# Attention with the softmax division moved from the probabilities to the outputs

**Profile.** The page is one execution under the profiler, slowest core; times in us unless marked ns, Lnnn a source line. Parts: engine busy times, 40 slices in busy tenths (PEclk is TensorE's granted clock), DMA queues, the critical chain, the costliest instruction groups (busy, mean ns, idle before and its releaser), DMA issues. The chain is left out here.

```text
span 2884.2 us, 43051 instructions
## 1 busy us (share of the span) xinstructions
PE 2690.6 (93%) x16932; PEld 2090.1 (72%) x16932; DVE 1531.5 (53%) x2425; ACT 904.4 (31%) x1863; POOL 502.9 (17%) x580
## 2 busy tenths in 40 slices
PE   7998988999999999999999999999999789888886
PEld 5876755888778888888887887888887655555543
DVE  5647478766764887657666644554443621111113
ACT  3235168333102455443433432430030211111111
POOL 1013300000001333320300063431020211111112
PEclk9999999999999999999999999999999889999998
DMA  4121120333642355597754230002203699999997
GB/s 145 56 81 34 44 81 34 102 109 106 206 159 100 117 191 160 173 351 235 254 203 98 45 45 2 2 2 74 59 5 124 249 374 420 420 419 416 412 394 278
DMA packets 186618, 488.86 MB, mean 169 GB/s; under 512 B 20520, under 2 KB 66728, under 8 KB 160816
## 3 DMA queue, kind: packets, MB, share of 16 engines
q1 hardware_dynamic: 175328, 467.58, 45.4%
q0 software_dynamic: 10512, 16.80, 1.6%
q10 hardware_dynamic: 576, 1.70, 0.2%
HBM read 420.55 MB, written 86.05 MB: 176 GB/s over the span
## 5 line engine op out<-in xcount | busy, mean ns | idle before, releaser
L512 PE MATMUL banks<-split_weights,hT_upper 128*128 128x512 f32 x1504 | 469.6, 393 | 7.8 <-DVE hT_lower L139 4.4
L512 PEld LDWEIGHTS banks<-split_weights,hT_upper 128*128 128x128 f32 x1504 | 282.2, 189 | 68.5 <-issue 6.6
L512 PE MATMUL banks<-split_weights,hT_lower 128*128 128x512 f32 x752 | 295.0, 392 | 0.0
L4283 DVE COPY ex_y<-banks 128x512 f32<-128x512 f32 x36 | 24.9, 692 | 416.9 <-PE banks L4200 416.9
L2372 PE MATMUL banks<-uT_lower 128*128 128x512 f32 x912 | 210.8, 389 | 0.7 <-DVE hT_spare L2115 0.7
L529 PE MATMUL banks<-hT_upper,split_weights 128*128 128x512 f32 x656 | 205.7, 391 | 1.7 <-PEq L4422 1.4
L4171 PE MATMUL banks<-expert_inner,ex_xT 128*64 128x256 f32 (+1 forms) x1056 | 177.5, 399 | 26.2 <-DMA expert_inner<-in_w_up 11.7
L2372 PEld LDWEIGHTS banks<-uT_lower 128*128 128x128 f32 x912 | 170.9, 188 | 36.4 <-DVE hT_spare L2115 1.1
L2044 PE MATMUL banks<-hT_upper,split_weights 128*128 128x512 f32 x576 | 188.9, 389 | 0.0
L512 PEld LDWEIGHTS banks<-split_weights,hT_lower 128*128 128x128 f32 x752 | 142.0, 189 | 30.4
L139 DVE TENSOR_TENSOR split_weights<-raw_weights,split_weights 128x512 fp32r<-128x512 f32 (+1 forms) x112 | 157.7, 1408 | 3.3 <-ACT split_weights L2064 2.0
(11 more groups left out here) (623 smaller groups left out, 5598.8 us busy)
## 6 DMA issues: line engine op xcount, KB each, us to landing
expert_inner<-in_w_gate SPq DMA_DIRECT2D x33, 1024.0 KB, 18.7
expert_inner<-in_w_up SPq DMA_DIRECT2D x33, 1024.0 KB, 29.8
expert_inner<-in_w_down SPq DMA_DIRECT2D x32, 1024.0 KB, 28.4
raw_weights<-in_w_in SPq DMA_DIRECT2D x28, 1024.0 KB, 6.6
hT<-in_w_down SPq DMA_DIRECT2D x44, 512.0 KB, 5.0
u_sums<-ff_scratch SPq DMA_DIRECT2D x16, 1024.0 KB, 5.5
hT_spare<-u_sums SPq DMA_DIRECT2D x32, 512.0 KB, 4.3
raw_weights<-in_w_up SPq DMA_DIRECT2D x28, 512.0 KB, 4.9
```

Of the source, the lines that this page charges most:

```text
L512: last = pe.matmul(bank, acts[x][:, r * KT // 2 + k, m * P:(m + 1) * P].bitcast(F32R), w[y][:, k, :].bitcast(F32R), start=(r == 0 and k == ...
L4283: nc.vector.tensor_copy(y[:, q, BANK:D], c.bank(5)).then_inc(y_dve, 1)
```

**Old kernel.**

| | us |
|---|---|
| median of 3 runs | 2883.51 |
| lowest, highest | 2882.08, 2886.23 |
| span of the profiled execution | 2884.2 |
| PE busy | 2690.6 (93%) |
| DVE busy | 1531.5 (53%) |
| ACT busy | 904.4 (31%) |
| POOL busy | 502.9 (17%) |
| attention, first score to its last product | 375.2 to 513.0 |

**Task.**

```python
def neighbourhood_attention(q, k, v, rpb):
    ...
    def one_row(r):
        ...
        sc = (jnp.einsum('bchd,bicjhd->bhcij', q_row, k_win).astype(jnp.float32)
              + bias.astype(jnp.float32)[None])
        p = jax.nn.softmax(sc.reshape(bsz, nh, GRID_W, win_r * NA_WIN_COLS), axis=-1)
        p = p.reshape(sc.shape).astype(v.dtype)
        return jnp.einsum('bhcij,bicjhd->bchd', p, v_win)
    ...

def memory_cross_attention(q, mem_n, w_mem_kv, g_mem_q, g_mem_k):
    ...
    sc = jnp.einsum('bshd,bmhd->bhsm', q, k).astype(jnp.float32)
    p = jax.nn.softmax(sc, axis=-1).astype(v.dtype)
    return jnp.einsum('bhsm,bmhd->bshd', p, v).reshape(bsz, s, MEM_W)
```

**Modification.** The probabilities are no longer multiplied by the reciprocals. They are turned as the exponentials left them, values are summed with them, and take multiplies the output by the reciprocals. An output tile has channels on partitions and queries along the row, so the reciprocals must get into that form: GpSimd copies each of the round's 2 or 4 columns of reciprocals to as many columns as a head has channels (128 x 128, spread), TensorE transposes that into the free part of the round's output bank (turn_spread), and ScalarE (local rounds) or VectorE (memory rounds) copies it back to SBUF over spread (spread_copy). Besides, the turned banks with an odd number are copied to pT by VectorE in place of ScalarE.

```diff
@@
-        normed = c.sem(mem, "at_normed")
+        spread_ready = c.sem(mem, "at_rden_spread")
+        spread_turned = c.sem(mem, "at_rden_turned")
+        spread_back = [c.sem(mem, "at_rden_back_by_" + n) for n in ("act", "dve")]
...
+        def by_dve(u):
+            return units[u][0] == "mem"
...
         @block.gpsimd
...
+            for r, u in enumerate(rounds):
+                if u == last + 1:
+                    pl.wait_ge(biased, 2 * na_before(last) + lowest % 2 + 1)
+                    pl.wait_ge(c.raw_landed, 16 * (C_BRANCH + 1))
+                    take_upper(nc.gpsimd, c.parts(C_BRANCH)[0], c.raw[:, :, :]).then_inc(c.upper_done, 1)
+                pl.wait_ge(rden_ready, u + 1)
+                if r >= 2:
+                    pl.wait_ge(out_taken, r - 1)
+                first, wide = (u, MEM_HD) if units[u][0] == "mem" else (u - 1, NA_HD)
+                src = rden[:, first:u + 1, :].rearrange("p u j -> p (u j)")
+                nc.gpsimd.tensor_copy(spread[:, r % 2, :].rearrange("p (h d) -> p h d", d=wide),
+                                      src.unsqueeze(2).to_broadcast([P, P // wide, wide])).then_inc(spread_ready, 1)
 
         @block.tensor
...
             def turn(u):
-                pe.wait_ge(normed, u + 1)
+                pe.wait_ge(exp_done, u + 1)
                 for i in range(banks_before[u], banks_before[u + 1]):
                     if i >= NT:
-                        pe.wait_ge(copied, i - NT + 1)
+                        pe.wait_ge(copied[i % NT], i // NT)
...
+            def turn_spread(u):
...
+                pe.wait_ge(spread_ready, r + 1)
+                if r >= 2:
+                    pe.wait_ge(out_taken, r - 1)
+                nc.tensor.transpose(c.bank(out_bank(r))[:, P:2 * P], spread[:, r % 2, :], c.k["ident"][:, :]).then_inc(spread_turned, 1)
+
             def values(u):
...
-                pe.wait_ge(copied, banks_before[u + 1])
-                if r >= 2:
-                    pe.wait_ge(out_taken, r - 1)
+                pe.wait_ge(spread_back[by_dve(u)], backs_before(r, by_dve(u)) + 1)
+                wait_copied(pe, banks_before[u + 1])
...
                 if i + 1 < n:
                     score(i + 1)
+                if i >= 2:
+                    turn_spread(i - 2)
                 if 1 <= i <= n:
                     turn(i - 1)
...
         @block.vector
...
-                nc.vector.tensor_copy(dst, c.bank(out_bank(r), P)).then_inc(out_taken, 1)
+                nc.vector.tensor_tensor(dst, c.bank(out_bank(r))[:, 0:P], spread[:, r % 2, :], ALU.mult).then_inc(out_taken, 1)
 
             for i in range(n + 3):
                 if i < n:
                     maximum(i)
                 if 1 <= i <= n:
-                    normalise(i - 1)
+                    invert(i - 1)
+                if i >= 2:
+                    spread_copy(i - 2)
                 if i >= 3:
                     take(i - 3)
+                if 1 <= i <= n:
+                    copy(i - 1)
...
         @block.scalar
...
+            def spread_copy(u):
+                if u in rounds and not by_dve(u):
+                    r = rounds_before[u]
+                    act.wait_ge(spread_turned, r + 1)
+                    nc.scalar.activation(spread[:, r % 2, :], c.bank(out_bank(r))[:, P:2 * P], ACT.Copy).then_inc(spread_back[0], 1)
+
+            for i in range(n + 2):
                 if i < n:
                     exps(i)
-                if i:
+                if i >= 2:
+                    spread_copy(i - 2)
+                if 1 <= i <= n:
                     copies(i - 1)
```

More of the change, by code:

```diff
@@ L1250, in attention @@
         rden = c.sb(mem, "at_rden", [P, n, 2])
+        spread = c.sb(mem, "at_rden_by_channel", [P, 2, P])
         odd_there = c.sem(mem, "at_v_odd_there")
@@ L1272, in out_bank, with wait_copied, backs_before @@
             return 6 + r % 2
+        def wait_copied(eng, banks):
+            eng.wait_ge(copied[0], (banks + 1) // 2)
+            if banks > 1:
+                eng.wait_ge(copied[1], banks // 2)
+        def by_dve(u):
+            return units[u][0] == "mem"
+        def backs_before(r, who):
+            return sum(by_dve(u) == who for u in rounds[:r])
+        rounds = [u for u in range(n) if rounds_before[u + 1] > rounds_before[u]]
         @block.sync
@@ L1405, in maximum, with invert, copy @@
                 nc.vector.tensor_scalar(nmx[:, u, :], mx[:, u, :], -1.0, None, ALU.mult).then_inc(max_ready, 1)
-            def normalise(u):
-                w = MEM if units[u][0] == "mem" else WINDOW
+            def invert(u):
                 dve.wait_ge(exp_done, u + 1)
                 nc.vector.reciprocal(rden[:, u, :], den[:, u, :]).then_inc(rden_ready, 1)
[L1411 to L1415, removed]
+            def spread_copy(u):
+                if u < n and u in rounds and by_dve(u):
+                    r = rounds_before[u]
+                    dve.wait_ge(spread_turned, r + 1)
+                    nc.vector.tensor_copy(spread[:, r % 2, :], c.bank(out_bank(r))[:, P:2 * P]).then_inc(spread_back[1], 1)
+            def copy(u):
+                for i in range(banks_before[u], banks_before[u + 1]):
+                    if i % NT:
+                        dve.wait_ge(turned, i + 1)
+                        if i >= NP:
+                            dve.wait_ge(out_there, round_of_bank[i - NP] + 1)
+                        nc.vector.tensor_copy(pT[:, i % NP, :], c.bank(4 + i % NT)).then_inc(copied[1], 1)
             def take(u):
@@ L1452, in copies, with spread_copy @@
                 for i in range(banks_before[u], banks_before[u + 1]):
[L1453 to L1458, removed]
+                    if i % NT == 0:
+                        act.wait_ge(turned, i + 1)
+                        if i >= NP:
+                            act.wait_ge(out_there, round_of_bank[i - NP] + 1)
+                        nc.scalar.activation(pT[:, i % NP, :], c.bank(4 + i % NT), ACT.Copy).then_inc(copied[0], 1)
+            def spread_copy(u):
+                if u in rounds and not by_dve(u):
+                    r = rounds_before[u]
+                    act.wait_ge(spread_turned, r + 1)
+                    nc.scalar.activation(spread[:, r % 2, :], c.bank(out_bank(r))[:, P:2 * P], ACT.Copy).then_inc(spread_back[0], 1)
+            for i in range(n + 2):
                 if i < n:
                     exps(i)
-                if i:
+                if i >= 2:
+                    spread_copy(i - 2)
+                if 1 <= i <= n:
                     copies(i - 1)
```

8 lines of the change are left out of this document (4 added, 4 removed).

**Predicted.** No engine is full in local attention rounds, so a chain of waits sets the pace. 2884.2 + 20.9 (local) + 2.1 (memory) - 2.7 (cast) = 2904.5 as a span, 2904 as a median; range 2896 to 2917.

**Effect.** Run time went up by 0.87%.

The changed kernel takes 2905.31 us (median of 4 runs, 2897.05 to 2917.86) against 2882.80 for the kernel before beside it: a ratio of 1.0087 [1.0066, 1.0108], some 22 us slower. The four runs are in the order of their mean granted clock: 2897.05 at 0.978, 2901.57 at 0.975, 2909.05 at 0.972, 2917.86 at 0.966. The profiled execution is the first of them, with a span of 2895.3.

What follows compares the result with a forecast made beforehand.

Steps and rivals of the forecast that it cites:

- The new chain: Local rounds: values waits for ScalarE's reciprocal copy behind the exponentials; a round takes about 7.15 us instead of 5.76.
- local term: Local rounds: 15 of the 16 pay 1.39 us each, +20.9 us.
- The rival that ends faster: Local rounds: reciprocals copied before the exponentials, values follows turn at once, 5.43 us a round, 2878; chance 0.04.
- Memory rounds: Memory rounds: the added transposition counts whole, 16 x 0.13 = +2.1 us; up to 4.9 with odd-bank copies partly exposed.
- The cast: GpSimd's cast in attention: it no longer holds up VectorE's multiplications, so the whole cost comes back, -2.7 us.
- The spread: GpSimd's spread in local and memory rounds: 0.31 us each, hidden before TensorE asks for it.
- The rival of a slow or locking GpSimd: Attention: 32 more GpSimd operations could hold up VectorE on the path, 32 x 0.31 = 10 us, so 2914; chance 0.08.
- TensorE's clock: Local rounds: the new 1.9 us wait lowers the clock, 1.2 us per round hit, 2910 to 2922; chance 0.3.
- forecast's own case: Local rounds: granted clock stays at 1.00 despite the new waits, as 5.2 of each 7.15 us are work; 2904 us.
- lower mark: Trace of before: a TensorE wait of 1.60 us left the clock at 1.00, while one of 2.41 was followed by 0.67.
- terms given for the upper bound: Whole kernel: 2904, plus 6 to 9 us for rounds with a fallen clock, plus 2.8 for dear memory rounds: 2917.

Runs made afterwards that it cites:

- filled one: Changed kernel with ten idle transpositions ahead of the wait of values in every local round: 2902.32 us, ratio 1.0060; on one chip with the changed kernel 2900.19, 1.0068.

**Why the prediction came out as it did.**

The forecast was 2904; the medians are 2905.31, 2907.96 and 2910.87. The number lies close, but one step behind it missed, and two terms of the sum were mis-sized.

- **The new chain: right, a little long.** The wait stands where it was put (L1389 for L1511). Six of its seven links measure within 0.03 of their price. The last, VectorE's copy to the next maximum, is 0.60, the low end of the 0.6 to 0.7. A round takes 7.06 instead of 7.15, 1.30 more than before and not 1.39. From the last memory take to the last local one of each group, the 16 intervals before add up to 91.9 us and after to 108.4; with the 2.63 that the cast gave back the local term is 19.1 in place of 20.9. The wait is 1.77 in the round shown, not 1.9.
- **Both halves of the loop: shown.** The rival that ends faster named the point from which it decides, whether the copy back stands ahead of the exponentials, and gave 5.43 a round and 2878. With the copy moved there the chip gave 5.39 and 2876.47. The prediction named no remedy in the other half; giving the odd banks back does as much (5.47).
- **Memory rounds: priced rightly where TensorE has no gap, below the bounds in all.** There an interval between takes grew from 1.81 to 1.93. But the last four of each group went from 1.81, 3.03, 2.60 and 2.60 to 2.32, 2.32, 2.51 and 2.57, which is 0.3 less. The first take came 1.6 later after the first score, in a stretch mostly at 1.2 GHz. From the first score through all 16 memory takes it is 42.1 us before and 43.2 after: 1.1 more, where I took 2.1 of 2.1 to 4.9.
- **The cast: right.** The round that held it was 8.39 in place of 5.76, that is 2.63 over; after the change nothing is left of it. That the cast holds VectorE's multiplications on SBUF is shown by its doubling: each cast holds one of them until 0.28 after its end. By the Trainium skill (SBUF — State Buffer, Who interferes with whom), of a GpSimd operation and a VectorE one in a two-port mode the one that comes second waits until the other is done; the trace agrees, with 1.94 and 2.11 in place of 0.49.
- **The spread: right.** 0.294 for the estimate of 0.31, and hidden. The rival of a slow or locking GpSimd (0.08) falls: twice the spread changed no local round, and one memory round by 0.07.
- **TensorE's clock: the step that failed.** The forecast's own case held the local rounds at 2.4 GHz, and put the fall at 0.3, because 5.2 of each 7.15 us are work. The first profile of the changed kernel comes near that case (one stretch of 3.4 us at 1.2 GHz), but the profile of the same kernel run again has four, of up to 10.3, and most executions are slower than any filled one. Its lower mark, the wait of 1.60 that left the clock at 1.00, does not hold either: the same wait was followed by 0.50 in the run with two casts. The size was off as well: a stretch adds some 2.9 us to two rounds (9.54 and 7.49 against 7.06), not 1.2 to one. By the Trainium skill (TensorE: Matmul & The Clock Gate, Part 1) the clock has two levels; the rows agree, with 0.50 and 1.00.

With the clock kept up, the change costs 17.1 and 20.6 us (the two filled runs, each against the kernel before on its chip) and +17.5 in the profiled stage; the sum had 20.3. The medians of the changed kernel itself lie 22.5, 25.6 and 31.2 above those of the kernel before, so the fall of the clock adds some 8 to the median, estimated from the means of these figures (10.7 on the one chip). So it is partly luck that 2904 came near: a sum that was up to 3 us high left out a loss that was then paid. (The terms given for the upper bound add up to 2916, not 2917.) What stays open is why some executions keep the clock through the same waits and others don't.

**What to carry to other kernels.**

Where engines run programs in order and no engine is full, follow one chain from an instruction to the same instruction a round later. Here a copy of 0.25 us cost 1.3 a round because it stood behind 1.42 us of exponentials while values waited for it, and because another copy tied values to the next maximum. Ask of each helper copy what stands ahead of it on its engine and who waits for it: one swap of two statements was worth some 30 us. Count a regular wait of TensorE twice, once for itself and once, with a real chance, for the clock behind it.

**What the hardware showed that was not expected.**

- Ten transpositions of the identity (1.26 us) in a wait that had to be stood anyway left the granted clock at 1.00 in all local rounds of both profiled executions, and the median on one chip was 10.7 us lower with them.
- The same program with the same waits of 1.77 us ran through one whole group of local rounds at 1.00 and fell to 0.50 in another execution, for 10.2 and 10.3 us at a time; its executions spread from 2896.0 to 2921.8, against 2896.2 to 2904.7 with the filling.
- Two multiplications of VectorE in SBUF, 0.49 each, took 1.94 and 2.11 beside two casts of GpSimd, each until 0.28 after a cast's end; a product with one operand in PSUM took its usual 0.29 inside the same cast.
